# Modulation rows summed by a selector in one PSUM bank and turned once per layer, a third of them in layer 1; router shift products behind the token sums

### What is the reference?

```python
def decoder_layer(x, c, positions, norm1_g, norm2_g, w_ada, b_ada, ...):
    mod = jax.nn.silu(c.astype(F32)) @ w_ada + b_ada
    shift1, scale1, gate1, shift2, scale2, gate2 = jnp.split(mod, 6, axis=-1)
    h = modulate(rms_norm_2(x, norm1_g), shift1, scale1)     # norm * (1 + scale) + shift
    ...                                                      # retention, RWKV-7 time mix, short convolution
    x = x + (gate1[:, None, :] * (merged.astype(x.dtype) @ w_o)).astype(x.dtype)
    h2 = modulate(rms_norm_2(x, norm2_g), shift2, scale2)
    y_moe = hier_moe(h2, w_router_group, b_router_group, w_router_expert, b_router_expert,
                     w_exp_gate, w_exp_up, w_exp_down)       # 32 experts, top 1 of 4 groups, then top 2 in it
    x = x + (gate2[:, None, :] * y_moe).astype(x.dtype)
    return x
```

### What does the change do?

- All sums of a layer go to one PSUM bank: the ones matrix is replaced by a window of a matrix with a single column of ones, so that group r lands in row r of each block of 32 rows, and the groups accumulate. A layer's six groups are copied out, turned by two 128x128 transposes, and copied once.
- The first block does 64 of the 96 rows (groups 0 to 7). The other 32 rows, 16 pieces of 1 MB, are done in the first decoder layer: loads behind slabs 7 to 12, VectorE rows in the RWKV norm and the retention, TensorE sums in the retention, the transposes and the modulation of the second decoder layer during the first layer's experts.
- The router's shift products are made for each layer by itself, after the token sums of that layer: VectorE sums over the eight feature tiles beforehand, TensorE does one product for the sums and eight for the rows, and 5 filler matmuls remain of 9. The bias is added to the router's before the token sums are added. Folding the gain into the router's weights moves with it.
- The load semaphores of the expert halves are no longer one for each layer.

```diff
 ADA_SLOTS, ADA_COLS, ADA_ROWS = 3, 1024, 2
 N_ADA = LAYERS * 6 * D // ADA_COLS
-ADA_BEHIND = (0, 0, 0, 3, 0, 3, 6, 5, 4, 5, 5, 5, 5, 5, 2)
+ADA_FIRST = 8
+ADA_BEHIND = (0, 0, 0, 3, 0, 2, 3, 4, 4, 4, 2, 2, 2, 3, 3)
+GROUPS_L = N_ADA // LAYERS
 ROW_F, ROWS = 32, P
 
...
-ADA_AT = (19, 21, 23, 26, 30, 33, 36, 39, 41)
+ADA_AT = (21, 25, 29, 33, 39)
 ADA_STEPS = {t: [("sum", g)] for g, t in enumerate(ADA_AT)}
-ADA_STEPS |= {t + 1: [("turn", g)] for g, t in enumerate(ADA_AT)}
-LATE_STEPS = [[], [], [("sum", 9)], [("turn", 9)]] + 8 * [[]] + [[("sum", 10)], [("turn", 10)]] + 4 * [[]] + [[("sum", 11)], [("turn", 11)]] + 4 * [[]]
+LATE_STEPS = [[] for _ in range(3 * ND)]
+LATE_STEPS[1], LATE_STEPS[4] = [("sum", 5), ("rows", 0)], [("turn", 0)]
+LATE_STEPS[14], LATE_STEPS[22] = [("sum", 6)], [("sum", 7), ("keep", 0)]
 ada_steps = lambda t: ADA_STEPS[t] if t in ADA_STEPS else []
 
 FIRST_SIGNALS = (
...
+
+    return k.picker[:, 31 - r:63 - r]
+
+
+def turned_mods(k, l, ps):
+
+
+    out = k.mods[:, l * 6 * ND:(l + 1) * 6 * ND].rearrange("p (g i c) -> p c i g", g=GROUPS_L, c=2)
+    return out, ps.rearrange("p (c i r) -> p c i r", c=2, i=4)[:, :, :, 0:GROUPS_L]
+
+
+def ada_pieces(k):
+
+    ada = k.io["w_ada_2"].rearrange("l g j p (r c) -> l g j p r c", r=ADA_ROWS)
+    return [ada[l, g, j] for l in range(LAYERS) for g in range(GROUPS_L) for j in range(ND // ADA_ROWS)]
 
 
...
         for kind, g in steps:
             if kind == "turn":
-                pe.wait_ge(sem.ada_stored, g + 1)
-                rows = k.const("ident").rearrange("p (i c) -> p i c", c=32)[:, :, 0]
+                pe.wait_ge(sem.ada_stored, 1)
                 for c in range(2):
-                    ins = nc.tensor.matmul(k.ps[:, 7, 4 * c:4 * c + 4], k.ada_rows[:, c * P:(c + 1) * P], rows, start=True, stop=True)
+                    ins = nc.tensor.transpose(k.ps[:, 7, 256 + c * P:256 + (c + 1) * P], k.ada_rows[:, c * P:(c + 1) * P], k.const("ident"))
                 ins.then_inc(sem.mods_turned, 1)
-                continue
-            pe.wait_ge(sem.ada_step, ND * (g + 1))
-            if g:
-                pe.wait_ge(sem.mods_copied, g)
-            for i in range(4):
-                r = slice(32 * i, 32 * i + 32)
-                ins = nc.tensor.matmul(k.ps[r, 7, 0:256], k.ones[:, 0:32], k.ada_sum[:, g % 2, i * 256:(i + 1) * 256], start=True, stop=True)
-            ins.then_inc(sem.ada_summed, 1)
+            elif kind == "sum":
+                pe.wait_ge(sem.ada_step, ND * (g + 1))
+                if g == GROUPS_L:
+                    pe.wait_ge(sem.mods_copied, 1)
+                for i in range(4):
+                    r = slice(32 * i, 32 * i + 32)
+                    ins = nc.tensor.matmul(k.ps[r, 7, 0:256], row_picker(k, g % GROUPS_L), k.ada_sum[:, g % 2, i * 256:(i + 1) * 256],
+                                           start=g % GROUPS_L == 0, stop=g in (GROUPS_L - 1, ADA_FIRST - 1), skip_group_check=True)
+                ins.then_inc(sem.ada_summed, 1)
 
     def take_sums(self, act, steps):
 
         k, nc, sem = self.k, self.nc, self.sem
         for kind, g in steps:
-            if kind == "turn":
-                act.wait_ge(sem.mods_turned, g + 1)
-                nc.scalar.activation(k.mods[:, 8 * g:8 * g + 8].rearrange("p (i c) -> p c i", c=2),
-                                     k.ps[:, 7, 0:8].rearrange("p (c i) -> p c i", i=4), ACT.Copy).then_inc(sem.mods_copied, 1)
-            else:
-                act.wait_ge(sem.ada_summed, g + 1)
+            if kind == "rows":
+                act.wait_ge(sem.ada_summed, GROUPS_L)
                 nc.scalar.activation(k.ada_rows[:, :], k.ps[:, 7, 0:256], ACT.Copy).then_inc(sem.ada_stored, 1)
+            elif kind == "turn":
+                act.wait_ge(sem.mods_turned, 1)
+                out, src = turned_mods(k, 0, k.ps[:, 7, 256:512])
+                nc.scalar.activation(out, src, ACT.Copy).then_inc(sem.mods_copied, 1)
+            elif kind == "keep":
+                act.wait_ge(sem.ada_summed, ADA_FIRST)
+                nc.scalar.activation(k.rest_t[:, :], k.ps[:, 7, 0:256], ACT.Copy)
 
     def scale(self, dve, rows):
...
         nc.gpsimd.memset(k.ones[:, :], 1.0)
+        nc.gpsimd.memset(k.picker[:, :], 0.0).then_inc(sem.picker_cleared, 1)
+        pool.wait_ge(sem.picker_cleared, 1)
+        nc.gpsimd.memset(k.picker[:, 31:32], 1.0)
         nc.gpsimd.memset(k.lru_w[:, :, :, :], 0.0).then_inc(sem.cleared, 1)
         nc.gpsimd.memset(k.xbc_raw[:, :, 0:TAPS - 1], 0.0).then_inc(sem.pads_cleared, 1)
...
         for r in range(N_X):
-            f.fill(pe, 16 + (r + 1) * 5 / 8)
+            f.fill(pe, 16 + (r + 1) * 6 / 8)
             pe.wait_ge(sem.masked, r + 1)
             if r >= 2:
...
             nc.vector.tensor_tensor(lm[:, r % 2, :, :, :], lm[:, r % 2, :, :, :], pair, ALU.mult).then_inc(sem.masked, 1)
-            f.scale(dve, 4 + 2 * (r + 1))
+            f.scale(dve, 4 + (r + 1))
             dve.wait_ge(sem.y_done, r + 1)
             dve.wait_ge(sem.off_added, 2)
...
     step(ins)
-    dve.wait_ge(sem.mods_copied, N_ADA)
     for l, cols in enumerate(k.cols_2):
-        mod = k.mod[:, l, :]
         nc.vector.tensor_scalar(k.keep[:, l, :], cols["mu"], -1.0, 1.0, ALU.mult, ALU.add)
-        step(nc.vector.tensor_tensor(mod, k.mods[:, l * 6 * ND:(l + 1) * 6 * ND], cols["b_ada"], ALU.add))
-        for n, name in enumerate(("norm1", "norm2")):
-            scale = mod[:, (3 * n + 1) * ND:(3 * n + 2) * ND]
-            ins = nc.vector.scalar_tensor_tensor(scale, scale, 1.0, cols[name], ALU.add, ALU.mult)
+    dve.wait_ge(sem.mods_copied, 1)
+    layer_modulation(k, dve, 0, step)
+    router_weights(k, dve, 0, step)
+
+
+def layer_modulation(k, dve, l, step):
+
+    mod, cols = k.mod[:, l, :], k.cols_2[l]
+    step(dve.tensor_tensor(mod, k.mods[:, l * 6 * ND:(l + 1) * 6 * ND], cols["b_ada"], ALU.add))
+    for n, name in enumerate(("norm1", "norm2")):
+        scale = mod[:, (3 * n + 1) * ND:(3 * n + 2) * ND]
+        ins = dve.scalar_tensor_tensor(scale, scale, 1.0, cols[name], ALU.add, ALU.mult)
     step(ins)
+
+
+def router_weights(k, dve, l, step):
+
+
+    by_row = lambda a, n: a.rearrange("p (j o) -> p j o", o=1).broadcast_to([P, a.shape[1], n])
+    mod, w = k.mod[:, l, :], k.w_router
+    mod_8 = k.const("mod_8").rearrange("p (o c) -> p o c", o=1).broadcast_to([P, 2 * ND, ND])
+    dve.tensor_tensor(k.spread_mod[:, :, :], mod_8, by_row(mod[:, 3 * ND:5 * ND], ND), ALU.mult)
+    for j in range(ND):
+        shift = mod[:, 3 * ND + j:3 * ND + j + 1]
+        if j:
+            step(dve.scalar_tensor_tensor(k.shift_sum[:, :], w[:, l, j, :], shift, k.shift_sum[:, :], ALU.mult, ALU.add))
+        else:
+            step(dve.tensor_scalar(k.shift_sum[:, :], w[:, l, j, :], shift, None, ALU.mult))
+    return dve.tensor_tensor(w[:, l, :, :], w[:, l, :, :], by_row(mod[:, 4 * ND:5 * ND], N_G + N_E), ALU.mult)
 
 
...
                 ins.then_inc(sem.out_used, 1)
-            if n == 2:
+            if n == 1:
                 modulation_turned(k, f, pe)
 
...
         step(nc.vector.scalar_tensor_tensor(rate, rate, 0.0, sp, ALU.max, ALU.add))
         step(nc.vector.tensor_scalar(rate, rate, 8.0, None, ALU.mult))
-        f.scale(dve, 86)
+        f.scale(dve, 50)
         dve.wait_ge(sem.z_att_silu, 1)
         dve.wait_ge(sem.out_copied, N_A)
...
         modulation(k, f, dve)
+        f.scale(dve, ND * ADA_FIRST)
         for b in (0, 2):
             dve.wait_ge(sem.x_summed, b + 1)
...
                 sp.wait_ge(sem.conv_ready, past.conv_ready + 1)
+                if l == 0:
+                    sp.wait_ge(sem.ada_summed, len(LATE_BANKS))
                 load_half(1)
             elif i == N_IN + 6:
                 load_half(2)
             elif i == N_IN + 7:
-                load_steps(0, 1, 3, sem.half_loaded[0][l])
+                load_steps(0, 1, 3, sem.half_loaded[0])
             elif i == N_IN + 8:
-                load_steps(3, 0, 2, sem.half_loaded[3][l])
+                load_steps(3, 0, 2, sem.half_loaded[3])
 
         for i in range(0 if l else N_EARLY, SLOTS):
             if l:
...
             early(i)
+            if l == 0 and i in LATE_BEHIND:
+                for p in range(late, late + LATE_BEHIND[i]):
+                    late_piece(k, y, sp, p)
+                late += LATE_BEHIND[i]
         for i in range(SLOTS):
             left(N_MIX - SLOTS + i)
             if i == SLOTS - 1:
-                load_steps(0, 0, 1, sem.half_loaded[0][l])
+                load_steps(0, 0, 1, sem.half_loaded[0])
             slot = (N_MIX * (l + 1) + i) % SLOTS
...
         y.products(pe, N_EARLY * ND)
-        if y.l == 0:
-            router_products(k, y, pe)
 
     @block.vector
     def _(dve):
         if y.l == 0:
             gains(k, y, dve, range(ND))
             sum_four(k, y, dve)
-            router_weights(k, y, dve)
         else:
             gains(k, y, dve, range(4, ND))
```

(129 more changed lines are left out.)

### What did one profiled run look like?

One profiled execution on the slowest core, in us unless ns is written; L12 is line 12 of the kernel. 1 busy time (PEld: TensorE's weight loads), 2 busy tenths in 40 slices (PEclk: granted clock), 3 DMA queues, 4 the chain that ended last, 5 costly groups with the idle time before them and its releaser, 6 DMA issues.

```text
span 1949.3 us, 24229 instructions
## 1 busy us (share of the span) xinstructions
PE 1614.2 (83%) x10773; PEld 1091.2 (56%) x10773; DVE 538.5 (28%) x1076; ACT 320.1 (16%) x635; POOL 17.6 (1%) x25
## 2 busy tenths in 40 slices
PE   7989889999999996656665699999999866565665
PEld 6776678887888862212222277878888322221222
DVE  4796883543121120000000047132012100000001
ACT  2432322322210020000000042221011100000001
POOL 0010000000000000000000000000000000000000
PEclk9999889999999998888887799999999988787888
DMA  7798964312359479999999962134783999999997
GB/s 272 267 383 338 342 255 141 130 46 87 130 189 393 173 306 431 431 430 430 430 433 431 425 229 87 46 130 165 276 313 152 414 430 430 431 430 431 432 431 300
DMA packets 90364, 585.75 MB, mean 300 GB/s; under 512 B 12248, under 2 KB 15120, under 8 KB 69648
## 3 DMA queue, kind: packets, MB, share of 16 engines
q1 hardware_dynamic: 87664, 580.34, 73.4%
q10 hardware_dynamic: 2592, 3.81, 0.5%
HBM read 583.05 MB, written 1.08 MB: 300 GB/s over the span
## 4 chain that ended last, share of the span: by engine, by line
PE 47%; DMA 33%; DVE 3%; ACT 1%; issue 0%; ACTq 0%; DVEq 0%
DMA expert_halves<-in_w_exp_down 18%; PE ps L1355 12%; DMA expert_halves<-in_w_exp_up 11%; PE ps L2280 9%; PE ps L2667 8%; DMA expert_halves<-in_w_exp_gate 4%; PE ps L2293 4%; PE ps L2318 3%; PE ps L2687 1%; PE ps L1358 1%; PE ps L2646 1%; PE ps L1346 1%; PE ps L1897 0%; DVE base_products L2065 0%; DVE gram L2020 0%
## 5 line engine op out<-in xcount | busy, mean ns | idle before, releaser
L2667 PE MATMUL ps<-expert_halves,gathered 128*32 128x512 f32 x2048 | 307.0, 754 | 201.0 <-DMA expert_halves<-in_w_exp_up 125.3
L2667 PEld LDWEIGHTS ps<-expert_halves,gathered 128*32 128x32 f32 x2048 | 75.9, 134 | 421.1 <-issue 193.3
L1355 PE MATMUL ps<-h,ring 128*128 128x256 f32 x1152 | 261.5, 383 | 0.0
L1355 PEld LDWEIGHTS ps<-h,ring 128*128 128x128 f32 x1152 | 216.2, 190 | 35.5 <-issue 4.5
L2828 DVE TENSOR_TENSOR gate_up_rows<-gate_up_rows,ps 128x512 f32<-128x512 f32 x16 | 11.0, 688 | 730.0 <-PE ps L2667 730.0
L2667 PE MATMUL ps<-expert_halves,gate_up_turned 128*32 128x512 f32 x1024 | 145.0, 717 | 75.0 <-DMA expert_halves<-in_w_exp_down 67.1
L2280 PE MATMUL ps<-h,ring 128*128 128x256 f32 x768 | 166.7, 379 | 0.0
L2280 PEld LDWEIGHTS ps<-h,ring 128*128 128x128 f32 x768 | 145.9, 190 | 19.8
L272 PE MATMUL ps<-u,ring 128*128 128x256 f32 x640 | 146.2, 383 | 0.8 <-ACT xbc_raw L362 0.8
L272 PEld LDWEIGHTS ps<-u,ring 128*128 128x128 f32 x640 | 119.5, 190 | 22.1 <-issue 4.2
L2667 PEld LDWEIGHTS ps<-expert_halves,gate_up_turned 128*32 128x32 f32 x1024 | 34.9, 128 | 172.5 <-issue 82.9
(11 more groups left out here) (489 smaller groups left out, 1486.3 us busy)
## 6 DMA issues: line engine op xcount, KB each, us to landing
expert_halves<-in_w_exp_gate SPq DMA_DIRECT2D x30, 4096.0 KB, 43.1
expert_halves<-in_w_exp_up SPq DMA_DIRECT2D x30, 4096.0 KB, 43.2
expert_halves<-in_w_exp_down SPq DMA_DIRECT2D x26, 4096.0 KB, 43.4
ring<-in_w_in SPq DMA_DIRECT2D x31, 2048.0 KB, 8.2
ada_ring<-in_w_ada SPq DMA_DIRECT2D x48, 1024.0 KB, 7.2
ring<-in_w_gate SPq DMA_DIRECT2D x12, 2048.0 KB, 8.1
expert_halves<-in_w_exp_down SPq DMA_DIRECT2D x8, 2048.0 KB, 9.1
ring<-in_w_branch SPq DMA_DIRECT2D x6, 2048.0 KB, 7.9
```

Of the source, the lines that this page charges most:

```text
L1355: ins = nc.tensor.matmul(k.ps[:, IN_BANK[t], 0:S], slab[:, j, c:c + w], k.h[:, j, :], start=j == 0, stop=j == ND - 1)
L2667: ins = nc.tensor.matmul(k.ps[r, bank, :], left[:, at + j, r], rows[:, i, :], start=at + j == 0, stop=last and j == 3)
```

### How fast was the old version?

| what | value |
|---|---|
| median of 3 runs (lowest, highest) | 1950.65 us (1950.59, 1956.39) |
| span of the profiled execution | 1949.3 us |
| TensorE matmul busy | 1614.2 us (83%) |
| VectorE, ScalarE busy | 538.5 us (28%), 320.1 us (16%) |
| DMA | 585.75 MB, mean 300 GB/s |
| chain that ended last: by engine | PE 47%, DMA 33%, DVE 3%, ACT 1% |
| chain, DMA of expert halves (down, up, gate) | 18%, 11%, 4% |
| VectorE on one row of the modulation (L326, 84 of them) | 1319 ns mean |
| DMA by slices of 49 us, 342 to 682 us (slices 8 to 14) | 130, 46, 87, 130, 189, 393, 173 GB/s |
| DMA from 731 us on, most slices of the first layer's experts | 430 to 433 GB/s |

### Faster or slower?

Change in run time: -1.5%.

The changed kernel took 1923.16 us (median of 4 runs, 1919.88 to 1925.99), the kernel before 1952.29 us in its 4 runs: a ratio of 0.9854, 95% interval 0.9842 to 0.9866, about 29 us or 1.5% faster. The profiled executions, 1949.3 and 1918.1 us, are compared here; they differ by 31.2 us. The stages are cut at instructions that both have, read from the two chains.

A forecast was written before the change was run, and what follows sets the result against it. TensorE's order was taken to bound the kernel until near 700 us, then the experts' loads at full DMA rate. 21 + 3.5 - 2.5 - 3 - 2.4 = 16.6 us less gave 1934 us, between 1926 and 1944.

The forecast's parts named there:

- TensorE's order sets the time until the experts' loads take over: Until near 700 us TensorE's order of work sets the time; gains ahead of the experts move the end by the same amount.
- 25 us net would leave the first block: First block: about 25 us less net, of which 21 kept because other waits would show.
- The waits for ScalarE's copies: First block: TensorE's waits for the copies between sum and turn, 11.2 and 2.9 us, should go.
- The wait for the mask product: First block: 6.7 us of waits for VectorE's mask product should shrink by about 3, with fewer modulation rows between those products.
- the 3 us counted for the output projection: Output projection: 40 passes behind the 5.7 us wait ran at 0.296 against 0.219 us; this 3 us clock loss should not return.
- The last sum: Output projection: VectorE may be late for the last sum, its 64th row standing behind the modulation; 3 us charged.
- 5 (turns) + 2.5 (sums): First block: twelve turns at about 0.5 us become one, saving 5 us; four sums at 0.64 us leave, 2.5 us.
- the handover between sum and turn: First block: waits for the copies between each sum and turn, 11.2 and 2.9 us, should go with the change.
- the allowance of 4 us for other waits: First block: of about 25 us less, only 21 kept, because other waits will show once these are gone.
- two sets of products leave the layer's head: Layer's head: two sets of products at 1.92 us each leave, 3.5 us less.
- the four late sums and a wait at the last of them: Retention: four sums come back, 2.5 us more; 32 rows behind 16 MB of loads may end after TensorE's fill, 3 charged.
- each router costs 1.2 us more: Each router: VectorE waits for 18 passes behind the token sums; with the added bias 1.2 us more, 2.4 for both layers.

### Why was the prediction right in direction and too small?

The main cause of the measured gain is that 32 of the 96 modulation rows left the first block, with VectorE's 1.3 us for each and their 16 MB of loads. TensorE had stood 21.6 us there waiting for work that VectorE delayed, directly or through ScalarE, and had run two stretches at a lower clock behind such waits. Two numbers show it. The changed kernel with the copy, turn and copy after each sum put back, its third still in the first layer, ended the first block at 286.6 us instead of 318.1 and took 1929.14 us. And the kernel before, with half the columns of each row loaded and worked on and everything else in its place, ended its first block at 290.2 us instead of 318.1 and took 1926.64 us against 1952.85 in its own comparison. The changed kernel ended the block at 281.9 us. The selector and the single turn gave 7.3 us of the block's 36.2 with all rows in place (310.8 us), and 4.7 us on top of the moved third (286.6 against 281.9); the traces differ by up to 1.9 us ahead of the first row, so these two are known to about 2 us.

- **That TensorE's order sets the time until the experts' loads take over, so that a gain ahead of them moves the end:** right. The first router's gathering came 29.6 us earlier and the end 31.2 us. The experts' stages changed by 0.2 and 1.1 us. That it holds for a few microseconds is not shown: with the last two late pieces issued ahead of the slab the gathering began 3.8 us earlier than in the changed kernel and the profiled execution ended 0.6 us earlier.
- **That 25 us net would leave the first block, of which 21 were kept because other waits would show:** this step failed, and it is the one that put the forecast of 1934 us too high; 36.2 us left the block. The waits for ScalarE's copies, 14.1 us, did go. The wait for the mask product lost 5.5 us, not 3. A second low-clock stretch was overlooked: from 199 to 218 us the clock was granted at 0.73, and the matmuls there took about 4.3 us longer than the same ones after, beside the 3 us counted for the output projection. The last sum waited 1.2 us where 3 were charged, and no other wait there grew by more than half a microsecond. Together: 14.1 + 5.5 - 0.4 (waits for the rows' sums, 0.8 to 1.2) + 5 (turns) + 2.5 (sums) + 3 + 4.3 = 34.0 of the 36.2 us; 0.9 more was gone before 77 us, ahead of the first row, and 1.3 us stay open.
- **Why those waits would go:** the prediction laid them to the handover between sum and turn, and the 3 us at the mask product alone to the rows. This step failed too. With the third moved back and the selector kept, 19.4 us of waits stayed, in part for other work of VectorE, and the kernel took 1945.08 us. They went with the rows. So the allowance of 4 us for other waits was far too small for the selector alone and not needed once a third of the rows was gone; that the forecast came within 11 us is in part luck, since the mechanism that it relied on gave 7.3 us of the block by itself.
- **That two sets of products leave the layer's head:** right, 3.5 us.
- **That the four late sums and a wait at the last of them cost 2.5 + 3 us in the first layer:** too small by 1.9 us. The sums (2.6) and the wait (2.75) were sized right; left out were the slower passes behind the wait (1.9 us). The stages up to the first branch product grew by 8.8 us, but 1.5 us of that are in the scan and not the late work's: with all rows back in the first block, or with the kernel before and half the rows' work, these stages were 1.5 us longer too. The wait came from the queue, not from VectorE's rows: with the last two pieces issued ahead of the slab the wait and the slow passes were gone. That kernel took 1918.92 us, a ratio of 0.9832 (0.9815 to 0.9848) beside 0.9854 (0.9842 to 0.9866), which does not tell the two apart.
- **That each router costs 1.2 us more:** right, 1.3 us each. The second layer shows 0.2 us less in all, since a few passes in its scan that ran slowly before (2.01 us for 4 where 1.06 is usual) ran at full clock, though TensorE had waited 1.9 us ahead of them in both kernels.

Whether the new places of the sums and of the tiles between the mask products add something of their own was not isolated: the moved third gave 31.5 us with them and with four turns and sums fewer, halving the rows' work and loads 27.9 us without them.

The Trainium skill, "TensorE: Matmul & The Clock Gate", section "What's actually happening", says that the array's clock is full only while TensorE has been busy and falls to half, 1.2 GHz, after idling. This case's traces agree: the slow stretches stand behind waits (2.93 and 3.95 us in attention, 5.7 us in the output projection, 2.75 us in the first layer), and the slow passes are gone in the runs that have none of these four waits. Not each wait was followed by one, as the 1.9 us in the second layer's scan show.

### What carries over to other kernels?

A wait for a small copy on a lightly loaded engine is to be followed one step further: here ScalarE was late since it had itself waited 9.28 us for VectorE, and VectorE was 95% busy in that stretch. Removing most of the copies left 19.4 of 21.6 us of waits, now in part for VectorE itself; taking work and loads off the busy engine left 3.3 us. When work is moved to a later stage, it is worth trying to issue its last pieces ahead of the large load that shares their queue: here that removed a wait of 2.75 us, though the time of the whole kernel did not clearly change. And before a difference between two traces is laid to the change, the same wait is to be looked for in the other runs: 1.5 us in the scan looked like a cost of the late rows and stood in three runs that have none.

### What did the runs show of the hardware?

- Halving a row's columns took VectorE's multiply-add from 1284 to 752 ns (median), but the first block ended only 11.0 us earlier. Two demands on one stream can hide each other: 11.0 and 3.8 us alone, 27.9 together.
- One row took 3.27 us instead of 1.28 in the kernel before, beside GpSimd's two additions. The timeline there:

```profile
113.76 5.72 POOL L867 TENSOR_TENSOR forget_wide<-forget_wide,first_constants 128x1024 f32<-128x1024 f32 x2 [111.34 <-DMA forget_wide<-forget_sums]
...
117.30 3.27 DVE L326 SCALAR_TENSOR_TENSOR ada_sum<-ada_ring,c_silu,ada_sum 128x1024 f32<-128x1024 f32 x1
```

  The Trainium skill, "GPSIMD Engine Reference", section "Specifications", says that GpSimd shares its interfaces to SBUF with VectorE and contends with instructions that read two SBUF inputs; the trace agrees, a row reads the piece and the running sum.
- A wait of 2.75 us was followed by slow passes in the first layer: 27 at 0.288 us each, a granted clock of 0.87 from 498 to 511 us, against 0.220 us and 1.00 in the run without the wait.
- The same wait need not have the same effect. In the second layer's scan TensorE waited 1.91 us for the same copy in the kernel before and 1.94 us in the changed one; the 4 passes that soon followed took 2.01 us and 1.06 us.
